# Hybrid decoder trunk on 8 cores: S5 inputs ahead of outputs on TensorE, CM2 from CM1 by a row exchange, layer norm of v in groups of four

## The edit

Four edits, all in the even mixer.

1. `pe_xj(j+2)` is put in front of `pe_yj(j)` on TensorE, in both halves; in half 0 also in front of `pe_x` or `pe_a` of that job, in half 1 behind the projections and units of that place. VectorE's order of jobs stays.
2. CM2 is CM1 with its 64 real and 64 imaginary rows exchanged and one half negated. VectorE writes a 128x128 exchange matrix SWL (two small operations), TensorE multiplies it with CM1 (8 matmuls of 512 columns, four before half 0's units and four behind them), and ScalarE copies the results into CM2 (8 copies of 128x512). The six operations for CM2 on VectorE go.
3. CMF becomes two tiles. The first, of four powers, no longer lies over BMT, so only the second waits for the last transpose of BMT; ScalarE copies CM1 in two parts, the first while VectorE is still at the second. The km matmuls of 128 columns become pairs of 64 columns.
4. The layer norm of v goes by groups of four chunks (`dve_v_stats`, `dve_v_scale`): four bn_stats, four bn_aggr, one operation each for epsilon, square root, reciprocal and offset over four columns, then four normalising copies. In half 0 the first group's statistics stand ahead of kd; in half 1 `dve_md` of jobs 2 and 3 stands between statistics and scale.

```diff
     def pe_yj(pe, st, j):
         if st == 0 and j == 0:
             pe.wait_ge(*S.toep_in[7])
-            pe.wait_ge(*S.cm1[0])
-            pe.wait_ge(*S.cm2[1])
+            pe.wait_ge(*S.cm2[7])
...
     def pe_setup_k(pe):
...
-                ins = pe.matmul(bk[:16, gi * 128:(gi + 1) * 128], BB1[:, g, :], cmv[:, g, 0:128], start=True, stop=True)
+                pe.matmul(bk[:16, gi * 128:gi * 128 + 64], BB1[:, g, :], cma[:, g, :], start=True, stop=True)
+                ins = pe.matmul(bk[:16, gi * 128 + 64:(gi + 1) * 128], BB1[:, g, :], cmb[:, g, 0:64], start=True, stop=True)
+    def pe_setup_c(pe, lo, hi):
+        if lo == 0:
+            pe.wait_ge(*S.cm1[1])
+        for q in range(lo, hi):
+            bk = take_bank_at(pe, q % 4, ("cm", q), "cm2", (q,))
+            pe.matmul(bk, SWL, sl4(CM1, q), start=True, stop=True).then_inc(*S.cm2m(q))
...
         pe_v(pe, 0, 4, 8)
+        pe_setup_c(pe, 0, 4)
         for (c0, n, ti, h) in UNITS(0):
             pe_unit(pe, 0, c0, n, ti, h)
+        pe_setup_c(pe, 4, 8)
         pe_xj(pe, 0, 0)
         pe_xj(pe, 0, 1)
         for j in range(3):
+            pe_xj(pe, 0, j + 2)
             pe_x(pe, 1, 3 * j, 3 * j + 3)
             pe_yj(pe, 0, j)
+        for j in range(3, 7):
             pe_xj(pe, 0, j + 2)
-        for j in range(3, 7):
             pe_a(pe, 1, 2 * j - 6, 2 * j - 4)
             if j >= 4:
                 pe_yt(pe, 0, j - 4)
             pe_yj(pe, 0, j)
-            pe_xj(pe, 0, j + 2)
...
         pe_v(pe, 1, 0, 4)
+        pe_xj(pe, 1, 2)
         pe_yj(pe, 1, 0)
-        pe_xj(pe, 1, 2)
-        pe_v(pe, 1, 4, 9)
+        pe_v(pe, 1, 4, 8)
+        pe_xj(pe, 1, 3)
+        pe_v(pe, 1, 8, 9)
         pe_yj(pe, 1, 1)
-        pe_xj(pe, 1, 3)
         for (c0, n, ti, h) in units[0:4]:
             pe_unit(pe, 1, c0, n, ti, h)
+        pe_xj(pe, 1, 4)
         pe_yj(pe, 1, 2)
-        pe_xj(pe, 1, 4)
...
+            act.activation(sd, sd, AF.Sqrt).then_inc(*S.v_sqrt(st, gr))
...
+            for i in range(4):
+                act.activation(VNT[:, 4 * gr + i, :], bank(("v", st, 4 * gr + i)), AF.Identity,
+                               bias=BNS[gr][:, 40 + i:41 + i], scale=BNS[gr][:, 36 + i:37 + i]
+                               ).then_inc(*S.vnt(st, 4 * gr + i))
...
+    def act_setup_c(act):
+        for q in range(8):
+            act.wait_ge(*S.cm2m[q])
+            act.copy(sl4(CM2, q), r4(bank(("cm", q)))).then_inc(*S.cm2(q))
...
-        act_v(act, 0)
+        act_v(act, 0, 0, 2)
+        act_setup_c(act)
...
-        for hb in range(2):
-            t0 = slice(4 * hb + 1, 4 * hb + 5)
-            small(T, over_t(C1, 4), over_h(LIM[:, :, t0], 4), ALU.mult)
-            small(TE, over_t(C2, 4), over_h(LRE[:, :, t0], 4), ALU.mult)
-            dve.tensor_tensor(CM2[:, :, 64 * hb:64 * hb + 64].rearrange("p g (t h) -> p g t h", t=4), T, TE, ALU.subtract
-                              ).then_inc(*S.cm2(hb))
-            dve.wait_ge(*S.cm2[hb])
-        dve.wait_ge(*S.bmm[7])
+        dve.tensor_copy(SWL[:, 0:64], ident[:, 64:128]).then_inc(*S.swl(0))
+        dve.tensor_scalar(SWL[:, 64:128], ident[:, 0:64], -1.0, None, ALU.mult).then_inc(*S.swl(1))
...
+            if hb:
+                dve.wait_ge(*S.bmm[7])
...
+        dve_v_stats(dve, 0, 0)
         for q in range(8):
             dve.wait_ge(*S.km[q])
...
+    def dve_v_stats(dve, st, gr):
+        M, n, bns = 128 if gr < 2 else NS, 4 if gr < 2 else 1, BNS[gr % 2]
...
+        for i in range(n):
+            dve.wait_ge(*S.v_mm[st, 4 * gr + i])
+            dve.bn_stats(bns[:M, 6 * i:6 * i + 6], bank(("v", st, 4 * gr + i))[:M, :]).then_inc(*S.v_bn(st, 4 * gr + i))
+        for i in range(n):
+            dve.wait_ge(*S.v_bn[st, 4 * gr + i])
+            dve.bn_aggr(bns[:M, 24 + 2 * i:26 + 2 * i], bns[:M, 6 * i:6 * i + 6]).then_inc(*S.v_mv(st, 4 * gr + i))
...
+    def dve_v_scale(dve, st, gr):
+        M, n, bns = 128 if gr < 2 else NS, 4 if gr < 2 else 1, BNS[gr % 2]
+        dve.wait_ge(*S.v_sqrt[st, gr])
+        dve.reciprocal(bns[:M, 36:36 + n], bns[:M, 32:32 + n]).then_inc(*S.v_rstd(st, gr))
...
     def dve_half0(dve):
-        dve_v(dve, 0, 0, 8)
+        dve_v_scale(dve, 0, 0)
+        dve_v_stats(dve, 0, 1)
+        dve_v_scale(dve, 0, 1)
...
-        dve_v(dve, 1, 0, 4)
+        dve_v_stats(dve, 1, 0)
         dve_md(dve, 1, 2)
+        dve_v_scale(dve, 1, 0)
         dve_job(dve, 1, 1)
-        dve_v(dve, 1, 4, 9)
+        dve_v_stats(dve, 1, 1)
         dve_md(dve, 1, 3)
+        dve_v_scale(dve, 1, 1)
+        dve_v_stats(dve, 1, 2)
+        dve_v_scale(dve, 1, 2)
+        dve_v_sample(dve)
```

More of the change, by code:

```diff
@@ L417, in build_program @@
     assert M_.w <= E_.w
+    BNS = [view(GAB_W + 1536 + 64 * i, [128, 64]) for i in range(2)]
+    SWL = view(E_.w, [128, 128], BF16)
     WST = view(CONVST_W, [128, 4, 128], BF16)
@@ L1668, in pe_setup_k @@
         pe.wait_ge(*S.cmf[1])
-        cmv = CMF.rearrange("p g t h -> p g (t h)")
+        cma, cmb = CMF[0].rearrange("p g t h -> p g (t h)"), CMF[1].rearrange("p g t h -> p g (t h)")
         for q in range(8):
@@ L1734, in pe_half1 @@
         pe_yt(pe, 1, 0)
+        pe_xj(pe, 1, 6)
         pe_yj(pe, 1, 4)
-        pe_xj(pe, 1, 6)
         pe_yt(pe, 1, 1)
+        pe_xj(pe, 1, 7)
         pe_yj(pe, 1, 5)
-        pe_xj(pe, 1, 7)
         pe_yt(pe, 1, 2)
@@ L1850, in act_ue, with act_v @@
             act.copy(sl4(U, q), r4(bank(("u", st, q)))).then_inc(*S.ue(st, q))
[L1852 to L1860, removed]
+    def act_v(act, st, lo, hi):
+        for gr in range(lo, hi):
+            M = 128 if gr < 2 else NS
+            sd = BNS[gr % 2][:M, 32:36 if gr < 2 else 33]
+            act.wait_ge(*S.v_eps[st, gr])
+            act.activation(sd, sd, AF.Sqrt).then_inc(*S.v_sqrt(st, gr))
+            if gr == 2:
+                continue
+            act.wait_ge(*S.v_off[st, gr])
+            for i in range(4):
+                act.activation(VNT[:, 4 * gr + i, :], bank(("v", st, 4 * gr + i)), AF.Identity,
+                               bias=BNS[gr][:, 40 + i:41 + i], scale=BNS[gr][:, 36 + i:37 + i]
+                               ).then_inc(*S.vnt(st, 4 * gr + i))
     def act_ye(act, st, j):
@@ L1916, in act_setup_k @@
     def act_setup_k(act):
+        cm = CM1.rearrange("p g (t h) -> p g t h", t=8)
+        act.wait_ge(*S.cmf[0])
+        act.copy(cm[:, :, 0:3, :], CMF[0][:, :, 1:4, :]).then_inc(*S.cm1(0))
         act.wait_ge(*S.cmf[1])
-        act.copy(CM1.rearrange("p g (t h) -> p g t h", t=8), CMF[:, :, 1:9, :]).then_inc(*S.cm1(0))
+        act.copy(cm[:, :, 3:8, :], CMF[1]).then_inc(*S.cm1(1))
         for q in range(8):
@@ L2164, in dve_p_zero @@
             dve.memset(P2[i][:, :, 0:1], 0.0).then_inc(*S.p_zero(i, 1))
[L2166 to L2202, removed]
@@ new lines, in dve_v_stats @@
+    def dve_v_stats(dve, st, gr):
+        M, n, bns = 128 if gr < 2 else NS, 4 if gr < 2 else 1, BNS[gr % 2]
+        if gr == 0 and st == 1:
+            dve.wait_ge(*S.ya[0, 1, 3])
+        if gr == 2:
+            dve.wait_ge(*S.vnt[st, 3])
+        for i in range(n):
[4 more added lines that the diff above has]
+            dve.bn_aggr(bns[:M, 24 + 2 * i:26 + 2 * i], bns[:M, 6 * i:6 * i + 6]).then_inc(*S.v_mv(st, 4 * gr + i))
+        dve.wait_ge(*S.v_mv[st, 4 * gr + n - 1])
+        var = bns[:M, 24:24 + 2 * n].rearrange("p (a b) -> p a b", b=2)[:, :, 1]
+        dve.tensor_scalar(bns[:M, 32:32 + n], var, 0.0, LN_EPS, ALU.max, ALU.add).then_inc(*S.v_eps(st, gr))
@@ new lines, in dve_v_sample @@
+    def dve_v_sample(dve):
+        st, ci, M, bns, bk = 1, 8, NS, BNS[0], bank(("v", 1, 8))
+        dve.wait_ge(*S.lng_in[0])
+        dve.wait_ge(*S.lnb_in[0])
+        dve.tensor_scalar(VT, bk[:M, :], bns[:M, 24:25], bns[:M, 36:37], ALU.subtract, ALU.mult
+                          ).then_inc(*S.v_norm(st, ci))
+        dve.wait_ge(*S.v_norm[st, ci])
+        dve.tensor_tensor(VT, VT, LNG, ALU.mult).then_inc(*S.v_g(st, ci))
+        dve.wait_ge(*S.v_g[st, ci])
+        dve.tensor_tensor(VN, VT, LNB, ALU.add).then_inc(*S.vn(st, ci))
+        dve.wait_ge(*S.vn[1, 8])
+        dve.wait_ge(*S.w00_in[0])
+        dve.wait_ge(*S.b0_in[0])
+        dve.tensor_tensor(GTOK, VN, W00, ALU.mult).then_inc(*S.gtok0(0))
+        dve.wait_ge(*S.gtok0[0])
+        dve.tensor_tensor(GTOK, GTOK, B0, ALU.add).then_inc(*S.gtok(0))
```

24 lines of the change are left out of this document (13 added, 11 removed).

## What the kernel has to compute

```python
def _even_mixer(x, s0, w_in, ..., w_out):
    z = x @ w_in                                  # (.., 1536) = u_a | u_b | v_b, 512 each
    y_a, s_last = _s5(u_a, s0, ...)               # 32 groups of 16 channels, 64 complex states each
    v_n = _layer_norm(v_b, sgu_g, sgu_bn)         # over the 512 channels of v
    y_b = u_b * _spatial_gate(v_n, sgu_w, sgu_b)  # chunks of 128 positions, 4 heads
    return jnp.concatenate([y_a, y_b], axis=-1) @ w_out, s_last, v_n

def _s5(...):
    bu = jnp.einsum('gpc,btgc->btgp', b_bar, ug)  # inputs into the states
    _, s = lax.associative_scan(..., (a, bu), axis=1)          # s_t = lam_bar * s_(t-1) + bu_t
    y = jnp.real(jnp.einsum('gcp,btgp->btgc', c_mat, s)) + d_skip * uf
    g = jax.nn.gelu(y)
    return g * jax.nn.sigmoid(g @ glu_w + glu_b), s_last
```

## Where the time went without the edit

| | |
|---|---|
| median of 3 runs | 1901.2 us (1898.04 to 1905.13) |
| the profiled execution | 1902.15 us, its span 1900.6 us on core 6, the slowest |
| spans of the 8 cores | 1876.5 to 1900.6 us |
| busy on core 6, of the span | TensorE matmuls 84%, VectorE 59%, ScalarE 50%, GpSimd 4% |
| even mixer, from the start to the last product of its half 1 | about 312 us |

### Its profile

The page is one execution under the profiler, slowest core; times in us unless marked ns, Lnnn a source line. Parts: engine busy times, 40 slices in busy tenths (PEclk is TensorE's granted clock), DMA queues, the critical chain, the costliest instruction groups (busy, mean ns, idle before and its releaser), DMA issues.

```text
span 1900.6 us, 32398 instructions; the slowest of 8 cores (1876.5 to 1900.6 us)
## 1 busy us (share of the span) xinstructions
PE 1600.0 (84%) x9819; PEld 906.0 (48%) x9895; DVE 1128.1 (59%) x2186; ACT 949.1 (50%) x2167; POOL 66.6 (4%) x169
## 2 busy tenths in 40 slices
PE   2576765989999989779999687999989876999995
PEld 1345334534444433234444365666656433666664
DVE  7967664277661543786642658766265468866445
ACT  3334503666552433775542277666343477766433
POOL 2000000000010000000000000001000000001000
PEclk9797975889999999899999798999999987999998
DMA  9210115123682059025690512478305742146302
GB/s 162 33 14 13 31 45 103 54 45 67 109 145 47 1 124 194 1 45 92 110 165 1 171 59 52 74 126 131 64 1 129 174 86 51 32 96 110 65 5 90
DMA packets 44190, 148.20 MB, mean 78 GB/s; under 512 B 12305, under 2 KB 12521, under 8 KB 35607
## 3 DMA queue, kind: packets, MB, share of 16 engines
q0 software_dynamic: 16160, 93.89, 29.1%
q1 hardware_dynamic: 27863, 52.24, 10.6%
HBM read 223.47 MB, written 18.07 MB: 127 GB/s over the span
## 4 chain that ended last, share of the span: by engine, by line
PE 56%; DVE 22%; DMA 9%; issue 7%; ACT 4%; SPq 1%; DVEq 1%; ACTq 0%; POOLq 0%
PE bank L950 16%; PE bank L927 12%; PE bank L932 12%; DMA arena<-w_gu 4%; DVE arena L743 4%; PE bank L874 3%; DVE arena L745 2%; PE bank L1182 2%; DMA arena<-gsd 2%; DVE arena L2020 2%; DMA gsd<-arena 2%; DVE arena L796 1%; PE bank L1597 1%; DVE arena L763 1%; PE bank L699 1%
## 5 line engine op out<-in xcount | busy, mean ns | idle before, releaser
L927 PE MATMUL bank<-arena 128*128 128x512 bf16 (+2 forms) x1747 | 347.8, 341 | 18.7 <-DMA arena<-w_gu 12.9
L932 PE MATMUL bank<-arena 128*128 128x512 bf16 (+2 forms) x1745 | 346.7, 341 | 11.9 <-DVE arena L1018 10.9
L950 PE MATMUL bank<-arena 128*128 128x344 bf16 (+2 forms) x1748 | 318.1, 337 | 0.6
L796 DVE SCALAR_TENSOR_TENSOR arena<-arena,bank 128x512 f32<-128x512 f32 (+2 forms) x160 | 92.8, 581 | 268.9 <-PE bank L950 217.9
L927 PEld LDWEIGHTS bank<-arena 128*128 128x128 bf16 x1760 | 172.7, 99 | 160.7 <-issue 28.4
L932 PEld LDWEIGHTS bank<-arena 128*128 128x128 bf16 x1760 | 173.1, 99 | 150.0 <-issue 16.7
L1027 DVE SCALAR_TENSOR_TENSOR arena<-arena 128x512 f32<-128x512 f32 (+2 forms) x220 | 141.6, 644 | 167.8 <-ACT arena L994 167.7
L950 PEld LDWEIGHTS bank<-arena 128*128 128x128 bf16 x1760 | 172.2, 98 | 134.3
L989 ACT COPY arena<-bank 128x512 f32<-128x512 f32 (+2 forms) x220 | 110.2, 501 | 223.4 <-PE bank L927 223.4
L711 ACT CAST arena<-arena 128x512 bf16<-128x512 f32 (+2 forms) x160 | 84.7, 529 | 241.4 <-DVE arena L796 225.8
L874 PE MATMUL bank<-arena 128*128 128x512 bf16 (+2 forms) x636 | 139.7, 363 | 26.4 <-ACT arena L1206 20.3
(11 more groups left out here) (247 smaller groups left out, 1813.7 us busy)
## 6 DMA issues: line engine op xcount, KB each, us to landing
arena<-w_gu POOLq DMA_DIRECT2D x44, 1024.0 KB, 10.3
arena<-w_dn POOLq DMA_DIRECT2D x32, 704.0 KB, 18.4
arena<-gsd SPq DMA_DIRECT2D x48, 263.0 KB, 6.8
arena<-xp SPq DMA_DIRECT2D x16, 512.0 KB, 13.0
arena<-w_inc POOLq DMA_DIRECT2D x8, 1024.0 KB, 15.7
yp<-arena SPq DMA_DIRECT2D x16, 512.0 KB, 3.4
gsd<-arena SPq DMA_DIRECT2D x16, 263.5 KB, 6.4
arena<-gsd SPq DMA_DIRECT2D x16, 262.8 KB, 7.9
```

What stands on the lines that cost most here:

```text
L796: dve.scalar_tensor_tensor(x, x, ALPHA, bank((tag, m))[:, :n], ALU.mult, ALU.add).then_inc(*S.res(tag, m))
L927: ins = pe.matmul(gb[:, :n], sv[:, k, j * 128:(j + 1) * 128], XB[:, k, c0:c0 + n], start=k == 0, stop=k == 7)
L932: ins = pe.matmul(ub[:, :n], sv[:, k, 256 + j * 128:256 + (j + 1) * 128], XB[:, k, c0:c0 + n], start=k == 0, stop=k == 7)
L950: ins = pe.matmul(bk, WDN[:, m, k * 128:(k + 1) * 128], HID[:, k, c0:c0 + n], start=k == 0, stop=k == NH - 1)
```

## Expected

The even mixer's chain (VectorE's setup, the norm's relay, job stalls) was taken to bound the kernel; 16.6 + 10.0 + 0 + 8.1 = 34.7 us off 1902.15, median predicted 1867, range 1852 to 1886.

## Timing with the edit

The edit saved 1.5% of the run time.

The median went from 1900.12 us (4 runs) to 1871.72 us (4 runs, 1868.87 to 1874.8): a ratio of 0.9847, 95% interval 0.9821 to 0.9873, or 28.4 us against 34.7 in the sum. The direction and the range held; the size was 6 us too large.

What follows compares the result with a forecast made beforehand.

Steps and rivals of the forecast that it cites:

- Setup: VectorE's operations for CM2 and CMF ahead of km: CMF would end 14.5 us earlier, at 82.9.
- km in 64 columns: Pairs of 64 columns in km and kd: 0.87 us a round taken; 3.5 us more if a pass costs as before.
- To the first gate of half 0: Setup and grouped norm in half 0: first gate at 110.3 against 126.89, 16.6 us gained.
- the exchange for CM2: Matmuls and copies making CM2 in half 0, hidden by waits and VectorE's work: price 0, without that cover 2.3 us.
- Jobs of half 0: All six VectorE stalls of half 0 go, 11.0 us; 10.0 after 1.0 off for the late end.
- The tail: End of half 0's jobs: last output 0.5 us late and ScalarE's last gelu; 1.0 us taken off.
- The norm in half 1: Grouped norm: first gate 1.7 us earlier, restarts -4.3, faster projections behind the bias +2.8; sum 0, bounds -4 and +4.
- Jobs of half 1: Four stalls of 2.60 us: the first gives 1.3, the second 1.6, the last two 5.2; together 8.1 us.
- A: Rival: TensorE becomes the bound, at low clock in half 0's jobs; 1877 to 1891 us, chance 0.16.
- B: Rival: the reordering swaps one VectorE wait for another, only the setup's 16.6 us stay; 1885 us, chance 0.06.
- C: Rival: half 1's norm gives 4 us and its units some 5 at full clock; 1852 to 1858 us, chance 0.10.
- D: Rival: clock stays at 1.2 GHz through the groups' bursts, gain gone from 20 slow runs; 1918 us at 30, chance 0.03.

Runs made afterwards that it cites:

- reorder_only: Kernel before, with only the inputs of job j+2 put ahead of the outputs of job j on TensorE in both halves; 1885.13 us, ratio 0.9906.
- no_groups: Changed kernel with the layer norm of v by single chunks, as before, in both halves; ratio 0.9835.
- lookahead: Changed kernel without groups: single chunks, statistics and root of chunk n+1 done before offset and copy of chunk n; 1864.15 us, ratio 0.9801.
- warm: Changed kernel with matmuls whose results nobody reads put into TensorE's four waits around the groups; 1863.82 us, ratio 0.9811.
- lookahead_warm: `lookahead` with matmuls whose results nobody reads (16, 18 and 18) in three of TensorE's waits; 1858.7 us, ratio 0.9779.
- setup_only: Changed kernel with the old order of inputs and outputs on TensorE and the norm by single chunks; 1885.34 us, ratio 0.9906.

## Looking back

### Why the prediction was right, and where it was not

**Setup: right.** CMF's last operation came 15.2 us earlier on the profiled cores and 14.8 as a mean; I had 14.5. The unknown, km in 64 columns, cost nothing: kd's last rounds stand 0.89 us apart, as reckoned, so the lower bound held and not the 3.5 us.

**To the first gate of half 0: 15.8 instead of 16.6.** On the profiled core the group itself went as worked out (8.34 for 8.1), but TensorE also waited 2.37 us ahead of the bias, and the first projection of u took 3.00 us where I had taken full speed. So it went on three cores; on the other five that projection took 1.89 us, and the group 8.75 to 9.5. Behind the first gate up to 0.7 us more was lost ahead of job 0. I had priced the exchange for CM2 at 0, and 0.5 us of this is its price: VectorE waits 0.37 us for `pe_xj(0,0)`, which waits for a copy into CM2, in every run with the exchange, and not at all in `reorder_only`. I had put nearly all of the 16.6 down to setup and grouping together. `no_groups` shows that grouping had at most 0.2 to 0.5 us of it.

**Jobs of half 0: right.** Six stalls of 11.0 us in the sum, 10.9 from job 0 to job 7 in the traces. The tail cost 1.0 to 1.4 where I had taken off 1.0. What is late next is ScalarE: in the changed kernel it works without a wait from 158.00 to 171.9, up to here. In `no_groups` the tail cost nothing, and in `reorder_only` and `lookahead`, without groups too, 0.9 and 1.0; no run shows why.

```profile
170.41 0.58 ACT L1884 COPY arena<-bank 128x512 f32<-128x512 f32 x1
...
171.37 0.57 ACT L1884 COPY arena<-bank 128x512 f32<-128x512 f32 x1
172.91 2.01 ACT L1894 ACTIVATE arena<-bank 128x512 f32<-128x512 f32 x2 [0.97 <-PE bank L1641]
```

**The norm in half 1: the step that failed.** The prediction had 1.7 - 4.3 + 2.8, rounded to 0; it measured -2.6. The first two terms were right: 4.0 us of restarts, and with these filled the first gate comes 1.4 us earlier than before. The third was not there. It said that TensorE's wait for the bias shrinks and "the slow projections behind it (3.57 and some 3.0) may run fast". The wait shrank, from 4.23 us to 1.85, and the projection still took 3.37. A second wait, of 1.90 us before and 1.97 now, for VectorE's product, stands between the two; no run takes one of the waits away without the other, so which of them does it stays open. Neither `warm` nor `lookahead` moved it (3.57 and 3.57 on their slowest cores); 18 matmuls ahead of the first wait did (1.89). The other projection, of some 3.0, did run fast in the changed kernel (1.92 on core 3), but that was the reading of one core: of the 8 before, it was slow on two and took 1.89 on six. Both projections lie behind the first gate, so their part would show in the next column. There is none: from the first gate to the fourth the mean was 7.8 us before, 8.0 and 7.8 in the two executions of the change, and 6.0 in `lookahead_warm`. I credited a faster clock to a place where the waits had only become shorter.

**Jobs of half 1: 6.9 to 7.2 instead of 8.1.** From the first gate to the eighth, the first stall gave 0.6 to 0.8 us, not 1.3; the rest gave 6.3 to 6.4 against 6.8. No run takes these stalls one by one, so where the last microsecond went stays open.

**The rivals.** A did not come: VectorE of `reorder_only` has no stall in half 0's jobs, and in the changed kernel 16 matmuls of `pe_a` take 3.62 us in jobs 5 and 6, full clock. B is refuted by `setup_only` beside `no_groups`. C asked for 4 us in half 1's norm; the changed kernel lost 2.6 there, and `lookahead` is what gains them (4.5); of C's 5 us in the units `lookahead_warm` brought 3.7. D was right in kind and far off in size: not 20 runs of eight matmuls, but the second group of four in either half, the samples' chunk and, on three cores, the first projections of half 0, in all 4.0 + 2.4 us by `warm`. Against the scatter of the runs the whole miss of 6 us is 0.3% of the time; the traces, not the times, show its cause.

### What to carry to other kernels

Before an order is chosen by what each engine waits, ask of every new wait of TensorE at which clock the burst behind it will run; where a wait only gets shorter, a faster clock isn't to be credited: here it came on some cores and not on others, while behind every wait that had been filled it came on all. In a relay between two engines, let each do its next item before it takes up the other's answer: here that gave more than batching four items. Where a wait ahead of a burst can't go, matmuls that nobody reads are worth trying, and a trace shows at once whether the burst behind them is fast.

### What the runs showed of the hardware

The length of a wait does not by itself tell the clock behind it. In `lookahead` TensorE waited 3.06 to 3.17 us ahead of the samples' chunk on all 8 cores; the eight matmuls took 1.89 us on three of them and 2.77 to 3.01 on five. In `lookahead_warm`, with the same wait (3.06) and nothing put directly ahead of it, they took 1.89 on all eight. Projections behind 2.37 us (the change) and behind 2.84 and 1.89 us with 0.66 us of work between (`lookahead`) were slow. What was done ahead of the wait differs between these places, and I have no run that varies it alone. So the speed behind one wait is to be read on several cores, not on the slowest alone.

In float32 a matmul of 64 columns costs half of one of 128: a round of kd waits for 8 passes of 128 columns before and for 16 of 64 now, and the rounds stand 0.87 us apart before and 0.89 now, or 0.109 and 0.056 us a pass. The Trainium skill, "TensorE: Matmul & The Clock Gate", section "Back-to-back issue gap", puts a floor of about 60 cycles under matmuls of up to 64 columns; the trace agrees in so far as these passes, longer than that, don't show it.
